# Group norm of the RWKV half: per 128-token chunk, with a centring product, folded scale and gate, and exp of log

### Which function is being tuned?

```python
def rwkv7_time_mix(p, mu, w0, w_up, a0, a_up, g_up, k_k, k_a, r_k, ln_g, ln_b):
    ...
    g = jax.nn.sigmoid(xg) @ g_up
    ...
    _, y = lax.scan(step, state0, (sf(r_h), sf(w_h), sf(k_h), sf(v_h), sf(kk), sf(a_h)))
    y = jnp.moveaxis(y, 0, 1)
    mean = jnp.mean(y, axis=-1, keepdims=True)
    var = jnp.mean(jnp.square(y - mean), axis=-1, keepdims=True)
    y = ((y - mean) * lax.rsqrt(var + RWKV_LN_EPS)).reshape(B, S, W) * ln_g + ln_b
    bonus = jnp.sum(r_h * k_h * r_k, axis=-1, keepdims=True) * v_h
    y = (y + bonus.reshape(B, S, W)) * g
    return y.astype(p.dtype)

def hybrid_layer(...):
    mods = jax.nn.silu(c) @ w_ada + b_ada
    ...
    x = x + gate1 * (jnp.concatenate([y_rwkv, y_moba], axis=-1) @ w_out)
    h = rms_norm(x, norm2_g) * (1.0 + scale2) + shift2
    y = moe_ffn(h.reshape(B * S, D), w_router, b_router, w_gate_up, b_gate_up, w_down, b_down)
    return x + gate2 * y.reshape(B, S, D).astype(x.dtype)
```

### What was edited?

The group norm is done for each 128-token chunk by itself. The mean is taken off by one product with `cen` (the identity less `blk` / 64) instead of a product, a copy and a subtraction. The inverse root is `exp(-0.5 * log(var + eps))` on ScalarE instead of a square root on ScalarE and a reciprocal on VectorE. The gate is folded into the bonus and into the scale ahead of time, on VectorE in the first solve: `bonus` becomes `(bonus + ln_b) * g` and `gT` becomes `g * ln_g`, so that two VectorE operations are left behind the root. The first chunk's norm runs inside the second solve. The products of `w_out` are ordered so that for each half the four k-tiles of the attention half come first, and TensorE waits for `y_ready` behind those of the first half; `ada_product(6)` to `(9)` now write to four banks of PSUM, and the waits between them go. Two declarations (`cen` in SBUF) and three lists of marks are left out of the diff.

```diff
@@ -235,6 +236,8 @@
         x_inv = [view(work_f, 3072, [8, HD]), view(ws, 15104, [8, HD])]
         xt_inv = [view(work_f, 3584, [8, HD]), view(ws, 15616, [8, HD])]
         w2 = view(work_f, 4608, [8, HD])
+        gn_sq = [view(ws, 6912 + 1024 * c, [RT, P]) for c in range(2)]
+        gn_y = [view(ws, 7424 + 1024 * c, [RT, P]) for c in range(2)]
         prow = view(ws, 0, [P])
         prow2 = view(ws, 128, [P])
 
@@ -846,6 +849,22 @@
                         mm(B(6)[p0:p0 + HD, m * HD:(m + 1) * HD], kitok[:, h * HD:(h + 1) * HD],
                            vtok[:, 0, h * HD:(h + 1) * HD], start=m == 0, stop=False, skip_group_check=True)
 
+            def group_centre(c, bank):
+
+                pe.wait_ge(S("yo_copied"), c + 1)
+                if c == 0:
+                    pe.wait_ge(*at("cen_ready"))
+                mm(B(bank), cen[:, :], yT[:, 0:RT, c * P:(c + 1) * P], start=True, stop=True)\
+                    .then_inc(S("gn_centred"), 1)
+
+            def group_spread(c, bank):
+
+                pe.wait_ge(S("gn_squared"), c + 1)
+                if c == 0:
+                    pe.wait_ge(S("gn_scaled"), 1)
+                mm(B(bank), blk[:, :], gn_sq[c].rearrange("p m t -> p (m t)"), start=True, stop=True)\
+                    .then_inc(S("gn_spread"), 1)
+
             for c in range(TT):
                 if c == 0:
                     pe.wait_ge(S("ktr_ready"), 4)
@@ -861,9 +880,10 @@
                 if c == 0:
                     for c_ in range(TT):
                         pe.wait_ge(S(f"xt_ready{c_}"), 6)
+                else:
+                    group_centre(0, 6)
+                    pe.wait_ge(S("ada_summed"), 5)
                 ada_product(4 + c, 7)
-                if c:
-                    pe.wait_ge(S("yo_copied"), 1)
                 pe.wait_ge(S("rr_a"), c + 1)
                 pe.wait_ge(S("rr_d"), c + 1)
                 for q in range(8):
@@ -871,6 +891,8 @@
                         last = mm(B(0)[a0:a0 + HD, q * HD:(q + 1) * HD], xt_inv[c][a0:a0 + HD, q, :],
                                   rr[a0:a0 + HD, q, :], start=True, stop=True)
                 last.then_inc(S("w_done"), 1)
+                if c:
+                    group_spread(0, 6)
                 wkv_out(c)
                 ada_turn(4 + c, 7)
                 pe.wait_ge(S("w_copied"), 2 * c + 1)
@@ -895,43 +917,37 @@
                               start=False, stop=m == RT - 1, skip_group_check=True)
                 last.then_inc(S("yo_done"), 1)
 
-            yrf = yT[:, 0:RT, :].rearrange("p m t -> p (m t)")
-            pe.wait_ge(S("yo_copied"), 2)
-            for j in range(2):
-                last = mm(B(j), blk[:, :], yrf[:, 512 * j:512 * (j + 1)], start=True, stop=True)
-            last.then_inc(*mark("gn_mean"))
+            def w_out_part(n, half, ks):
+
+                for jj in range(2):
+                    j = 2 * half + jj
+                    for k in ks:
+                        last = mm(bank2(4 + 2 * (n - 18) + half)[:, jj, :], slot8(pro_slot(n))[:, k, j * P:(j + 1) * P],
+                                  yT[:, k, :], start=k == 4 and jj == 0, stop=k == 3, skip_group_check=True)
+                return last
+
+            group_centre(1, 0)
             pe.wait_ge(S("ada_summed"), 6)
             ada_product(6, 7)
-            ada_product(7, 6)
-            pe.wait_ge(*at("gn_sq"))
-            gsq = work_f[:, 0:1024]
-            for j in range(2):
-                last = mm(B(2 + j), blk[:, :], gsq[:, 512 * j:512 * (j + 1)], start=True, stop=True)
-            last.then_inc(*mark("gn_var"))
+            group_spread(1, 5)
+            ada_product(7, 2)
             ada_turn(6, 7)
-            ada_turn(7, 6)
-            pe.wait_ge(S("ada_summed"), 7)
-            ada_product(8, 7)
-            pe.wait_ge(S("ada_summed"), 8)
-            ada_product(9, 6)
-            ada_turn(8, 7)
-            ada_turn(9, 6)
-
-
+            ada_turn(7, 2)
+            ada_product(8, 1)
+            ada_product(9, 3)
+            ada_turn(8, 1)
+            ada_turn(9, 3)
+            arrived(18)
+            w_out_part(18, 0, range(4, KT))
             pe.wait_ge(*at("y_ready"))
-            for n in (18, 19):
-                arrived(n)
-                if n == 19:
+            w_out_part(18, 0, range(4)).then_inc(S("halves_used"), 1)
+            for half in range(1, 4):
+                n = 18 + half // 2
+                if half == 2:
+                    arrived(19)
                     pe.wait_ge(S("ada_summed"), 10)
-                w = slot8(pro_slot(n))
-                for half in range(2):
-                    b = 4 + 2 * (n - 18) + half
-                    for jj in range(2):
-                        j = 2 * half + jj
-                        for k in range(KT):
-                            last = mm(bank2(b)[:, jj, :], w[:, k, j * P:(j + 1) * P], yT[:, k, :],
-                                      start=k == 0, stop=k == KT - 1)
-                    last.then_inc(S("halves_used"), 1)
+                w_out_part(n, half % 2, range(4, KT))
+                w_out_part(n, half % 2, range(4)).then_inc(S("halves_used"), 1)
 
             pe.wait_ge(*at("x2sq"))
             for k in range(KT):
@@ -1497,33 +1513,36 @@
                     if l > 1:
                         ac.wait_ge(S(f"xp{c}"), l - 1)
                     A(y_inv[c], q8(B(lv[c][0])), ACT.Copy).then_inc(S(f"y_copied{c}"), 1)
+            def group_square(c, bank):
+                ac.wait_ge(S("gn_centred"), c + 1)
+                A(gn_sq[c], q8(B(bank), RT), ACT.Square).then_inc(S("gn_squared"), 1)
+
+            def group_root(c, bank):
+                ac.wait_ge(S("gn_spread"), c + 1)
+                ch.link(A(gn_sq[c], q8(B(bank), RT), ACT.Ln, bias=small[:, 1:2], scale=1.0 / HD))
+                A(gn_sq[c], gn_sq[c], ACT.Exp, scale=-0.5).then_inc(S("gn_root"), 1)
+
             for c in range(TT):
                 ac.wait_ge(S("r_done"), c + 1)
                 A(rr[:, 0:4, :], q8(B(2)[:, 0:T], 4), ACT.Copy).then_inc(S("rr_a"), 1)
+                if c:
+                    group_square(0, 6)
                 ada_copy(4 + c, 7)
                 ac.wait_ge(S("w_done"), 3 * c + 1)
                 A(uu, q8(B(0)), ACT.Copy).then_inc(S("w_copied"), 1)
+                if c:
+                    group_root(0, 6)
                 ac.wait_ge(S("w_done"), 3 * c + 2)
                 A(w2[HD:P, :, :], q8(B(1)[HD:P, :]), ACT.Copy).then_inc(S("w_copied"), 1)
                 ac.wait_ge(S("yo_done"), c + 1)
                 A(yT[:, 0:RT, c * P:(c + 1) * P], q8(B(4), RT), ACT.Copy).then_inc(S("yo_copied"), 1)
 
-            gsq = view(work_f, 0, [RT, T])
-            gmean = view(work_f, 1024, [RT, T])
-            ac.wait_ge(*at("gn_mean"))
-            for j in range(2):
-                last = A(gmean[:, 2 * j:2 * j + 2, :], bank2(j), ACT.Copy, scale=1.0 / HD)
-            last.then_inc(*mark("gn_meanc"))
-            ac.wait_ge(*at("gn_cent"))
-            A(gsq, yT[:, 0:RT, :], ACT.Square).then_inc(*mark("gn_sq"))
+            group_square(1, 0)
             ada_copy(6, 7)
-            ada_copy(7, 6)
-            ac.wait_ge(*at("gn_var"))
-            for j in range(2):
-                last = A(gmean[:, 2 * j:2 * j + 2, :], bank2(2 + j), ACT.Sqrt, bias=small[:, 1:2], scale=1.0 / HD)
-            last.then_inc(*mark("gn_rs"))
-            ada_copy(8, 7)
-            ada_copy(9, 6)
+            group_root(1, 5)
+            ada_copy(7, 2)
+            ada_copy(8, 1)
+            ada_copy(9, 3)
 
             ac.wait_ge(*at("x2_ready"))
             dma(b_down, a["b_down"][0], S("b_down_in"))
@@ -1829,6 +1848,17 @@
                                 small[:, 30:32].unsqueeze(2).broadcast_to([P, 2, T]), ALU.mult)\
                     .then_inc(S("moba_p"), 1)
 
+
+            def group_scale(c, bank):
+                ve.wait_ge(S("gn_squared"), c + 1)
+                V.tensor_tensor(gn_y[c], q8(B(bank), RT), gT[:, :, c * P:(c + 1) * P], ALU.mult)\
+                    .then_inc(S("gn_scaled"), 1)
+
+            def group_out(c):
+                ve.wait_ge(S("gn_root"), c + 1)
+                ve.wait_ge(S("gn_scaled"), c + 1)
+                ch.link(V.tensor_tensor(gn_y[c], gn_y[c], gn_sq[c], ALU.mult))
+                return V.tensor_tensor(yT[:, 0:RT, c * P:(c + 1) * P], gn_y[c], bonus[:, :, c * P:(c + 1) * P], ALU.add)
 
             def b8(v):
                 return v.unsqueeze(1).broadcast_to([P, 8, HD])
@@ -1871,7 +1901,20 @@
             for c in range(TT):
                 ve.wait_ge(S("r_done"), c + 1)
                 V.tensor_copy(rr[:, 4:8, :], q8(B(3)[:, 0:T], 4)).then_inc(S("rr_d"), 1)
+                if c:
+                    group_scale(0, 6)
                 ada_sum(4 + c, 7)
+                if c == 0:
+                    ve.wait_ge(*at("g_copied"))
+                    ve.wait_ge(*at("bonus_ready"))
+                    for m in range(RT):
```

(37 more changed lines are left out.)

### Where does the old version spend its time?

The page is one execution under the profiler, slowest core; times in us unless marked ns, Lnnn a source line. Parts: engine busy times, 40 slices in busy tenths (PEclk is TensorE's granted clock), DMA queues, the critical chain, the costliest instruction groups (busy, mean ns, idle before and its releaser), DMA issues.

```text
span 1646.4 us, 20399 instructions
## 1 busy us (share of the span) xinstructions
PE 1538.4 (93%) x8422; PEld 791.8 (48%) x8423; DVE 347.3 (21%) x665; ACT 288.6 (18%) x451; POOL 36.7 (2%) x86
## 2 busy tenths in 40 slices
PE   5999897969999999999999999999999999999998
PEld 3885783743333333333333333333333785788543
DVE  2243433141212111212112121111211232310002
ACT  2223312021112121111111111111111232100000
POOL 5000110000000000000000000000000000000000
PEclk9999997959999999999999999999999999999999
DMA  9632115928999999999999999999999922444420
GB/s 354 245 114 102 53 53 196 376 103 347 428 426 430 428 429 427 430 429 428 429 429 428 428 430 429 428 429 429 428 428 429 341 103 103 154 153 154 153 102 25
DMA packets 75037, 503.22 MB, mean 306 GB/s; under 512 B 5278, under 2 KB 8496, under 8 KB 50416
## 3 DMA queue, kind: packets, MB, share of 16 engines
q1 hardware_dynamic: 72240, 498.22, 73.8%
q10 hardware_dynamic: 2752, 4.34, 0.8%
HBM read 501.49 MB, written 1.05 MB: 305 GB/s over the span
## 4 chain that ended last, share of the span: by engine, by line
PE 70%; DMA 24%; DVE 3%; ACT 2%; ACTq 1%; issue 1%; SPq 0%; DVEq 0%
DMA ring<-in_w_gate_up 23%; PE psum L1039 16%; PE psum L1075 9%; PE psum L1285 6%; PE psum L1300 5%; PE psum L598 5%; PE psum L1107 3%; PE psum L1003 3%; PE psum L531 3%; PE psum L987 2%; PE psum L932 2%; PE psum L1242 2%; PE psum L1310 2%; PE psum L1032 1%; PE psum L645 1%; PE psum L1257 1%
## 5 line engine op out<-in xcount | busy, mean ns | idle before, releaser
L1039 PE MATMUL psum<-ring,work 128*64 128x512 f32 x2048 | 458.1, 598 | 43.9 <-DMA ring<-in_w_gate_up 43.9
L1039 PEld LDWEIGHTS psum<-ring,work 128*64 128x64 f32 x2048 | 140.7, 137 | 359.8 <-issue 270.3
L1075 PE MATMUL psum<-ring,work 128*64 128x512 f32 x1024 | 226.8, 595 | 1.6
L2021 DVE TENSOR_SCALAR work<-psum 128x512 f32<-128x512 f32 x32 | 22.1, 692 | 637.4 <-PE psum L1039 637.4
L1075 PEld LDWEIGHTS psum<-ring,work 128*64 128x64 f32 x1024 | 71.5, 137 | 136.3 <-issue 129.9
L1569 ACT ACTIVATE work<-work 128x512 f32<-128x512 f32 x32 | 20.1, 629 | 441.4 <-DVE work L2021 441.4
L1285 PE MATMUL psum<-xT,ring 128*128 128x256 f32 x448 | 96.9, 379 | 0.0
L1285 PEld LDWEIGHTS psum<-xT,ring 128*128 128x128 f32 x448 | 85.0, 190 | 11.5
L1300 PE MATMUL psum<-ring 128*128 128x512 f32 x192 | 82.6, 592 | 0.0
L598 PE MATMUL psum<-hT,ring 128*128 128x256 f32 (+1 forms) x368 | 80.4, 380 | 1.1 <-DMA ring<-in_w_in 1.1
L598 PEld LDWEIGHTS psum<-hT,ring 128*128 128x128 f32 (+1 forms) x368 | 68.3, 186 | 13.3 <-ACT hT L1375 1.3
(11 more groups left out here) (420 smaller groups left out, 1275.3 us busy)
## 6 DMA issues: line engine op xcount, KB each, us to landing
ring<-in_w_gate_up SPq DMA_DIRECT2D x128, 2048.0 KB, 32.0
ring<-in_w_down SPq DMA_DIRECT2D x72, 2048.0 KB, 35.3
ring<-in_w_ada SPq DMA_DIRECT2D x12, 2048.0 KB, 10.0
ring<-in_w_up SPq DMA_DIRECT2D x8, 2048.0 KB, 7.6
ring<-in_w_in SPq DMA_DIRECT2D x6, 2048.0 KB, 14.1
ring<-in_w_out SPq DMA_DIRECT2D x4, 2048.0 KB, 8.1
ring<-in_w_in_sb SPq DMA_DIRECT2D x4, 2048.0 KB, 22.8
ring<-in_w_mem_kv SPq DMA_DIRECT2D x1, 2048.0 KB, 8.9
```

The costliest lines, as they stand in the source:

```text
L1039: ins = mm(B(1 + u)[CAP * h:CAP * (h + 1), :], xe[:, k % 4, k // 4, :], w[:, k % 2, c0:c0 + 512], start=False, stop=k == KT - 1)
L1075: last = mm(B(3)[CAP * h:CAP * (h + 1), :], act[:, k % 4, k // 4, :], w[:, k % 4, 512 * h:512 * (h + 1)], start=k == 0, stop=k == KT - 1)
```

### What were the times without the change?

| what | us |
|---|---|
| time, median of three runs | 1650.49 |
| the profiled execution's own time | 1648.1 |
| its span in the trace | 1646.4 |
| PE (TensorE matmul) busy | 1538.4 (93%) |
| PEld (weight load) busy | 791.8 (48%) |
| DVE (VectorE) busy | 347.3 (21%) |
| ACT (ScalarE) busy | 288.6 (18%) |
| chain that ended last: PE, DMA, DVE, ACT | 70%, 24%, 3%, 2% |
| mean DMA rate | 306 GB/s |

### Faster or slower?

About level: a run takes 0.43% less time than it did.

The changed kernel took 1643.48 us (median of 13 runs) against 1650.35 us before: ratio 0.9957, 95% interval [0.9942, 0.9972], or 7.1 us less (4.6 to 9.6). Two later measurements of the same kernel, on two chips, gave 0.9964 [0.9951, 0.9976] and 0.9939 [0.9913, 0.9965]. One launch of the changed kernel, the first that was profiled, took 7954.69 us with TensorE slow from its first to its last product; it is left out of the ratio and of every comparison (without it the median is 1643.27), and the lines of after come from a later launch of the same kernel.

A forecast was written before the change was run, and what follows sets the result against it. A latency chain through second solve, group norm, w_out, router and experts was taken to bound the kernel; 8.5 us gained, 3.5 lost in the solves and 2.4 gained in w_out gave about 7 us less: 1643.5 us, range 1637 to 1650.

The forecast's parts named there:

- TensorE's own queue binds once the norm's chain is short: Between second solve's output and w_out: TensorE's remaining products and waits take about 14 us instead of 22.6, gaining 8.5 us.
- The reciprocal is the large piece of the old chain: In the old group norm ahead of w_out: VectorE's reciprocal alone holds 6.55 of the 22.6 us.
- The norm's own chain takes 8 to 10 us: In the changed group norm: its shortened chain up to y_ready, the gated output, takes an estimated 8 to 10 us.
- The solves lose 3.5 us: Centring and spreading products lengthen the second solve by 2 to 3.8 us; the folded gate delays the first about 0.8.
- w_out wins 2.4 us by starting at the full clock: At w_out: with no idle TensorE ahead, it avoids its half-clock start and takes about 28 us instead of 30.3.
- What is gained ahead reaches the end one for one: From the chain ahead of the expert loop to the end: the loop starts when the router is done, passing gains on fully.

### Why was the prediction right, and where a step was missing?

The prediction was 1643.5 us, and 1643.5 us was measured. That the two agree so closely is in part luck, as the terms below show. The main cause is shown: before, TensorE was done with its modulation work and then waited 7.5 us for the group norm's last VectorE pass before it could begin w_out; in the changed kernel that wait is 0, and w_out starts 14.4 us behind the first norm product that follows the second solve, instead of 22.6.

- *TensorE's own queue binds once the norm's chain is short, about 14 us.* Right. It was 14.4 us, the gated output was ready 4.0 us before TensorE came to it, and 1.88 us of idle products put ahead of w_out moved its start by 1.8 us.
- *The reciprocal is the large piece of the old chain.* Right, with a limit that the prediction implied and did not say: replacing square root and reciprocal by log and exp, and nothing else, in the kernel before gave 4.9 us (2.0 to 7.8), where the whole change gave 5.9 on the same chip; but putting square root and reciprocal back into the changed kernel lost nothing that the times show (ratio to before 0.9951, beside 0.9939 to 0.9964 with log and exp). The rest of the change had shortened the chain enough by itself. Either is sufficient for most of the gain, and the two don't add, since only TensorE's wait can be won. That the products with w_out begin with the attention half played no part either: the gated output came before TensorE reached them.
- *The norm's own chain takes 8 to 10 us.* Near: 10.35 us in the traced launch, from the first norm product of the second chunk to the gated output.
- *The solves lose 3.5 us.* The added work is right: the centring and spreading products took 2.0 and 1.1 us, and the folded gate delayed the first solve by about 0.3 us (0.8 was forecast), about 3.4 in all. But the stretch from the first solve to the second's output was only 2.0 us longer in one launch of the changed kernel, as the clock there came back sooner (the modulation product behind the centring took 2.62 us, and 3.57 before), and 3.5 in another. With the solve's code unchanged, three launches spread from 33.2 to 38.5 us over the same stretch, so no single pair of traces gives this term. That it is worth something to have the first chunk's norm inside the solve isn't shown: with it behind the second solve the kernel was as fast or faster (ratios to before 0.9925 and 0.993). There the first chunk's centring filled the time in which ScalarE copies the solve's output, and the modulation product behind it ran at the full clock, 1.92 us instead of 3.32; that these are the reason was not tested.
- *w_out wins 2.4 us by starting at the full clock.* Right as to size: 27.64 us instead of 30.30. Filling most of the old wait with idle products, in the kernel before, did not bring that about: 2.4 us of gap were left, the mean granted clock over the next 4.65 us was 0.63, and w_out took 29.58 us. That the clock alone is worth 2.7 us of the whole time is therefore read from the traces and not shown by a run.
- *What is gained ahead reaches the end one for one.* From the expert loop on it does: 1275.2 us from its first large product to the end in both traces. Between w_out and the loop it doesn't, and this is the step that missed: in the traced launch the sum of squares of the second RMS norm, 3.3 us behind w_out, took 5.42 us instead of 3.73, at a mean granted clock of 0.68, and so gave back 1.7 us. The sum came out right because the solve had lost less than forecast in that launch, which is luck: +2.0 for the solve, -8.1 from the solve's output to w_out, -2.7 in w_out, +1.7 behind it, together -7.0 (-6.98 from the start times), where the prediction had +3.5, -8.5, -2.4 and nothing behind w_out. The other trace of the changed kernel, with +3.5 for the solve, adds up to -5.4.

What stays open is the third decimal. The launches of the changed kernel in the first measurement spread from 1640.5 to 1646.1 us, nearly as much as the whole change is worth, and the traces show the solve's alternating products (0.36 us each at the full clock, 0.62 at the half) changing their clock at other places in other launches. The Trainium skill, in "TensorE: Matmul & The Clock Gate", section "What's actually happening", states that the point where the clock rises varies between runs of one kernel. The two traces of the changed kernel agree: these products began at the full clock in one and at the half in the other, and the whole stretch took 36.1 and 37.6 us. Differences of 2 us between variants were read from stages of single traces and are not resolved in the times.

The kernel before also has a tail that the changed one lacks: 18 of its 69 launches took 1654.75 to 1656.59 us and the others at most 1653.39, while none of 27 launches of the changed kernel took over 1646.8 (the one launch of 7954.69 us aside). These launches are a part of the measured gain: without them the means differ by 5.6, 5.3 and 6.7 us where the ratios say 7.1, 5.9 and 10.1. None of them was traced, so what makes them longer, and whether the change removed it, stays open.

### What carries over to other kernels?

When two chains meet, count what the second one needs before pricing the first: the gain of a shorter chain ends where the other engine's queue begins to bind, here after 7.5 us of waiting, and several edits to the same chain then share that one gain. Undo one part of a finished change to see whether it still carries anything. Work of the engine that binds is not hidden by moving it into an earlier stage that is a chain on the same engine: the first chunk's two norm products, 3.1 us, gained nothing inside the second solve, and doubled there they took 2.7 us more in the trace. Look for a place where that engine waits.

### What did the runs show that was not expected?

- A short gap was followed by nearly as long a w_out as a long one. Behind a gap of 1.8 or 2.4 us the granted clock was 0.64 and 0.63 over its first 4.7 us and it took 29.6 us; behind 7.5 us the clock was 0.50 over the first 4.9 us and it took 30.3; behind no gap it was 1.00 throughout and it took 27.6. Each gap was traced in one launch.
- The sum-of-squares product behind w_out took 5.3 to 5.4 us in five of the seven traces in which w_out had started at the full clock, and 3.7 us in the other two and in all three in which w_out had started below it, with the same 3.3 us wait ahead of it. No run here shows why.
- One launch of the changed kernel took nearly five times as long. The first lines of its page:

```profile
span 7953.0 us, 20407 instructions
## 1 busy us (share of the span) xinstructions
PE 7915.5 (100%) x8422; PEld 2730.3 (34%) x8423; DVE 342.4 (4%) x671; ACT 290.0 (4%) x452; POOL 35.5 (0%) x86
```

DVE and ACT were busy as long as ever, and PE 5.1 times as long (7915.5 to 1540.7 us), while the granted clock was recorded as 1.00 throughout. No run of the kernel before, and no other run here, did this.
